# Layer norm, routing and gather of the experts in quarters and on two engines; separate signals in the triangular solve

## The edit

- Layer norm: the scaling is done in four quarters, each followed by its own shift and its own signal. The router and the first projection of the attention layer wait quarter by quarter.
- Router: the products of both token halves and the transposes of the tokens go by quarter. The token banks are ordered by half of the width.
- Gather: ScalarE copies the high parts and the tails, VectorE the low parts; before, ScalarE copied all but the tails. Two weight tiles are rounded at other places in ScalarE's order.
- Gates: their products come ahead of the first up product instead of behind it. The third `up_low` comes ahead of the first hidden step.
- In the first half of an up product each step has its own wait for the hidden step that frees its banks; before, all such waits came first.
- The order of the groups is loaded into the DMA queue's registers one group at a time.
- RWKV: the products for AK of both lanes come before those for RK, in other banks; the masks on RK come after the XT of level 0; `z` and `zt` have signals of their own, as have the updates of `X` and `XT`, and VectorE no longer waits for its own updates.
- In the mLSTM stage five signals become one counter (left out below).

The core of the diff, indentation cut by twelve columns:

```diff
+AK_BANK, RK_BANK = ((4, 5), (7, 2)), ((6, 0), (3, 1))
...
-            for ln, q in lanes:
-                for j in range(4):
-                    lo, k, h2 = 64 * (j % 2), 2 * q + j // 2, j // 2
-                    for o, (l, r) in enumerate((("b", "a"), ("k", "a"), ("b", "r"), ("k", "r"))):
-                        last = mm(bank(4 * ln + 2 * (j % 2) + o // 2, P, (o % 2) * T + h2 * P),
-                                  til[l][lo:lo + 64, k, ts], til[r][lo:lo + 64, k, ts], start=True,
-                                  stop=True)
-                last.then_inc(S("pair_scores"), 1)
+            for r, banks in (("a", AK_BANK), ("r", RK_BANK)):
+                for ln, q in lanes:
+                    for j in range(4):
+                        lo, k, h2 = 64 * (j % 2), 2 * q + j // 2, j // 2
+                        for o, l in enumerate(("b", "k")):
+                            last = mm(bank(banks[ln][j % 2], P, o * T + h2 * P),
+                                      til[l][lo:lo + 64, k, ts], til[r][lo:lo + 64, k, ts], start=True,
+                                      stop=True)
+                    last.then_inc(S("pair_scores"), 1)
...
                     line.next("y_copied")
+                    line.next("rk_ready" if lvl == 1 else "xt_upd")
                     y, xt = RL(ln, "Y"), RL(ln, "XT")
                     if lvl < 6:
                         for c in range(4):
-                            mm(bank(RB[ln]["z"], P, c * P), xt[:, c * P:(c + 1) * P],
-                               y[:, c * P:(c + 1) * P], start=True, stop=True)
+                            last = mm(bank(RB[ln]["z"], P, c * P), xt[:, c * P:(c + 1) * P],
+                                      y[:, c * P:(c + 1) * P], start=True, stop=True)
+                        last.then_inc(S("z_ready"), 1)
                     for c in range(4):
                         last = mm(bank(RB[ln]["zt"], P, c * P), y[:, c * P:(c + 1) * P],
                                   xt[:, c * P:(c + 1) * P], start=True, stop=True)
-                    last.then_inc(S("z_ready"), 1)
+                    last.then_inc(S("zt_ready"), 1)
...
-        pe.wait_ge(S("x_ready"), XR[ph])
         take(f"router{l}")
-        by_token(f"router{l}", 7, 0, 20, 20, 20, ("moe_b", 20 * l)).then_inc(slot_free, 1)
-
-        for tt in range(2):
-            for k in range(KT):
-                last = nc.tensor.transpose(bank(2 * tt + k // 4, P, (k % 4) * P),
-                                           x3[:, k, tt * P:(tt + 1) * P], ident)
-            last.then_inc(S("route_turned"), 1)
+        w = piece(f"router{l}")
+        for b in range(4):
+            x_bank(ph)(b)
+            for k in (2 * b, 2 * b + 1):
+                for tt in range(2):
+                    mm(bank(6 + tt, 20), x3[:, k, tt * P:(tt + 1) * P], w[:, k * 20:(k + 1) * 20],
+                       start=(k == 0), stop=False)
+            if b == 3:
+                for tt in range(2):
+                    last = row_bias(bank(6 + tt, 20), "moe_b", 20 * l, 20)
+                last.then_inc(slot_free, 1)
+            for k in (2 * b, 2 * b + 1):
+                for tt in range(2):
+                    last = nc.tensor.transpose(bank(2 * (k // 4) + tt, P, (k % 4) * P),
+                                               x3[:, k, tt * P:(tt + 1) * P], ident)
+            if b % 2 == 1:
+                last.then_inc(S("route_turned"), 1)
...
+                    pe.wait_ge(S("xg_low" if part else "xg_high"), KT * l + k - 1)
...
+        pe.wait_ge(S("xg_high"), KT * (l + 1))
+        pe.wait_ge(S("xg_low"), KT * (l + 1))
...
+        line.next("gw_ready")
+        for b in range(BLOCKS):
+            for tt in range(2):
+                last = mm(bank(3, 4, b * 4), pick[:, tt * SLOTS + b * P:tt * SLOTS + (b + 1) * P].bitcast(F32),
+                          W(R_AT + 224 + 4 * tt, 4), start=(tt == 0), stop=(tt == 1))
+        last.then_inc(S("route_turned"), 1)
         line.next("xg_ready")
...
             steps = range(M_FIRST[q], M_LAST[q] + 1)
             low = ring_low[INDEX[f"mu{l}.{q}"] % RING]
-            for s in steps:
-                if s >= 2:
-                    pe.wait_ge(S("hid_full"), m0 + s - 1)
             for h in range(2):
                 g = 2 * q + h
                 pe.wait_ge(S("up_split"), 4 * FF_TILES + 2 * PAIRS * l + g + 1)
                 for s in steps:
                     b = M_STEPS[s][1]
+                    if h == 0 and s >= 2:
+                        pe.wait_ge(S("hid_full"), m0 + s - 1)
...
-                gates()
+                line.next("pickT_ready")
...
+        def main_high(k):
+            act.wait_ge(S("gathered"), 2 * KT * l + 2 * k + 1)
+            dst = xg[0][:, 0:4 * D].rearrange("p (b k t) -> p b k t", b=4, t=P)[:, :, k, :]
+            fn(dst, tiles(bank(k % 2), P), ACT.Copy).then_inc(S("xg_high"), 1)
+
+        def tails(half):
+            for part in range(2):
+                act.wait_ge(S("gathered"), 2 * KT * l + 2 * (4 * half + 3) + part + 1)
+                last = fn(xg[part][:, 4 * D + half * 512:4 * D + half * 512 + 512], bank(4 + 2 * part + half),
+                          ACT.Copy)
+            return last
+
+        for half in range(2):
             line.next("route_turned")
-            fn(x_tok[0][:, tt * D:(tt + 1) * D], flat(2 * tt, 2), ACT.Copy).then_inc(S("xtok_rounded"), 1)
-        for k in range(KT):
-            for part in range(2):
-                line.next("gathered")
-                dst = xg[part][:, 0:4 * D].rearrange("p (b k t) -> p b k t", b=4, t=P)[:, :, k, :]
-                fn(dst, tiles(bank(2 * part + k % 2), P), ACT.Copy).then_inc(S("xg_main"), 1)
+            fn(x_tok[0][:, half * D:(half + 1) * D], flat(2 * half, 2), ACT.Copy).then_inc(S("xtok_rounded"), 1)
+        for k in range(4):
+            main_high(k)
+        tails(0)
+        main_high(4)
         line.next("route_in")
         fn(W(R_AT + 96, 10), W(R_AT + 96, 10), ACT.Exp).then_inc(S("route_exp"), 1)
+        main_high(5)
+        up_high(0)
+        main_high(6)
+        main_high(7)
+        tails(1).then_inc(S("xg_ready"), 1)
+        up_high(1)
         line.next("route_turned")
         fn(pickT[:, :], flat(0, 3)[:, 0:BLOCKS * T], ACT.Copy).then_inc(S("pickT_ready"), 1)
-        up_high(0)
-        up_high(1)
+        line.next("route_turned")
+        fn(W(R_AT + 240, 20), bank(3, 20), ACT.Copy).then_inc(S("gslot_copied"), 1)
+        up_high(2)
...
-    done(tt_(x3, x3, over_tiles(RSTD), ALU.mult))
-    for k in range(KT):
-        last = ts_(x3[:, k, :], x3[:, k, :], V("ln_g", at + k), V("ln_b", at + k), ALU.mult, ALU.add)
-        if k % 2 == 1:
-            last.then_inc(S("x_ready"), 1)
+    for b in range(4):
+        done(tt_(x3[:, 2 * b:2 * b + 2, :], x3[:, 2 * b:2 * b + 2, :], over_tiles(RSTD, 2), ALU.mult))
+        for k in (2 * b, 2 * b + 1):
+            last = ts_(x3[:, k, :], x3[:, k, :], V("ln_g", at + k), V("ln_b", at + k), ALU.mult, ALU.add)
+        last.then_inc(S("x_ready"), 1)
...
-                ak, rk = RL(ln, "AK"), RL(ln, "RK")
+                ak = RL(ln, "AK")
                 for par in range(2):
-                    b = 4 * ln + 2 * par
-                    tt_(tiles(ak[:, par * 512:(par + 1) * 512], P), tiles(bank(b), P), strict, ALU.mult)
-                    last = tt_(tiles(rk[:, par * 512:(par + 1) * 512], P), tiles(bank(b + 1), P), incl,
-                               ALU.mult)
+                    last = tt_(tiles(ak[:, par * 512:(par + 1) * 512], P), tiles(bank(AK_BANK[ln][par]), P),
+                               strict, ALU.mult)
                 done(last, "ak_ready")
             for ln in range(2):
                 line.next("lvl_ready")
                 done(tt_(tiles(RL(ln, "XT"), P), tiles(RL(ln, "MTL"), P),
                          ident.unsqueeze(1).broadcast_to([P, 4, P]), ALU.add), "xt_ready")
+            for ln in range(2):
+                line.next("pair_scores")
+                rk = RL(ln, "RK")
+                for par in range(2):
+                    last = tt_(tiles(rk[:, par * 512:(par + 1) * 512], P), tiles(bank(RK_BANK[ln][par]), P),
+                               incl, ALU.mult)
+                done(last, "rk_ready")
             for lvl in range(1, 7):
                 for ln in range(2):
-                    line.next("z_ready")
                     if lvl < 6:
-                        tt_(RL(ln, "X"), RL(ln, "X"), bank(RB[ln]["z"]), ALU.add)
-                    done(tt_(RL(ln, "XT"), RL(ln, "XT"), bank(RB[ln]["zt"]), ALU.add), "x_upd")
+                        line.next("z_ready")
+                        tt_(RL(ln, "X"), RL(ln, "X"), bank(RB[ln]["z"]), ALU.add).then_inc(S("x_upd"), 1)
+                    line.next("zt_ready")
+                    tt_(RL(ln, "XT"), RL(ln, "XT"), bank(RB[ln]["zt"]), ALU.add).then_inc(S("xt_upd"), 1)
...
+        def main_low(k):
+            dve.wait_ge(S("gathered"), 2 * KT * l + 2 * k + 2)
```

(125 more changed lines are left out.)

## The computation

```python
# RWKV-7 mixer, 16 heads of width 64, the recurrence over time
def step(state, inp):
    r_t, w_t, k_t, v_t, ka_t, kb_t = inp
    sa = jnp.einsum('bhvk,bhk->bhv', state, ka_t)
    state = (state * w_t[:, :, None, :] + sa[..., None] * kb_t[:, :, None, :]
             + v_t[..., None] * k_t[:, :, None, :])
    return state, jnp.einsum('bhvk,bhk->bhv', state, r_t)

# second block, two layers: mixer, layer norm, experts, layer norm
h = layer_norm(DEEPNORM_ALPHA * h + y, ln_g[layer, 0], ln_b[layer, 0])
y = hier_moe(h, ...)
h = layer_norm(DEEPNORM_ALPHA * h + y, ln_g[layer, 1], ln_b[layer, 1])

# hier_moe: 4 groups of 4 experts; best group, then the best 2 experts in it
g_logits = (xt @ wr_g + br_g)
e_all = jnp.einsum('nd,gde->nge', xt, wr_e) + br_e
gates = jnp.einsum('nk,nke->ne', e_w, one_hot(expert_id))
h = silu(xc @ wg) * (xc @ wu)          # all experts, hidden width 512 each
out = (h * gates per expert) @ wd
```

## Baseline

| quantity | before |
|---|---|
| median of 3 runs | 2913.64 us |
| the profiled execution's own time | 2914.33 us |
| its span in the trace | 2912.5 us |
| TensorE matmul busy | 2556.1 us (88%) |
| VectorE busy | 1588.6 us (55%) |
| ScalarE busy | 1003.3 us (34%) |
| GpSimd busy | 82.5 us (3%) |
| chain that ended last | PE 80%, DVE 14%, ACT 3%, issue 2%, DMA 1% |
| mean granted TensorE clock | 0.933 of full speed |
| read from memory | 496.33 MB, 171 GB/s over the span |

### Profiler output for the unedited kernel

How to read it: one execution, slowest core, us unless ns; L and a number is a source line. 1 busy time by engine, 2 the same in 40 slices (tenths; PEclk the granted TensorE clock), 3 DMA queues, 4 the chain that set the end, 5 groups by cost and what they waited for, 6 DMA issues and landing times.

```text
span 2912.5 us, 35944 instructions
## 1 busy us (share of the span) xinstructions
PE 2556.1 (88%) x15162; PEld 2208.6 (76%) x15162; DVE 1588.6 (55%) x2189; ACT 1003.3 (34%) x1230; POOL 82.5 (3%) x116
## 2 busy tenths in 40 slices
PE   4998878998998968887999976799998988699997
PEld 3998458998995748875998746577887856577886
DVE  6884257857874253334653143446995044445995
ACT  2332144334332111112332030435773022435773
POOL 0000000000000013220000000000000000000000
PEclk9999889999999969998999977799999989799999
DMA  7884305765772300001653400446994320445992
GB/s 302 321 313 143 116 15 209 292 242 202 290 285 87 130 1 1 1 1 65 232 189 138 151 2 0 188 174 235 371 369 187 126 84 1 188 173 219 369 368 83
DMA packets 47247, 499.70 MB, mean 172 GB/s; under 512 B 4968, under 2 KB 9448, under 8 KB 9840
## 3 DMA queue, kind: packets, MB, share of 16 engines
q1 hardware_dynamic: 42480, 490.52, 44.6%
q10 hardware_dynamic: 4608, 6.89, 0.7%
HBM read 496.33 MB, written 1.06 MB: 171 GB/s over the span
## 4 chain that ended last, share of the span: by engine, by line
PE 80%; DVE 14%; ACT 3%; issue 2%; DMA 1%; POOL 0%; ACTq 0%; DVEq 0%
PE PS L494 25%; PE PS L1005 21%; PE PS L536 12%; PE PS L852 2%; PE PS L459 2%; PE PS L787 1%; DVE ring_low L2078 1%; PE PS L784 1%; PE PS L776 1%; DVE down_low L2084 1%; PE PS L477 1%; PE PS L1104 1%; ACT m_w_down L1441 1%; DMA xT<-x_in 1%; PE PS L624 1%
## 5 line engine op out<-in xcount | busy, mean ns | idle before, releaser
L494 PE MATMUL PS<-x_part_hi,w_up_hi 128*128 128x256 f32 x1408 | 407.4, 289 | 31.1 <-DVE x_part_lo L1612 22.6
L494 PE MATMUL PS<-x_part_hi,w_up_lo 128*128 128x256 f32 x1408 | 403.5, 287 | 0.0
L494 PE MATMUL PS<-x_part_lo,w_up_hi 128*128 128x256 f32 x1408 | 403.3, 286 | 0.0
L2078 DVE TENSOR_TENSOR ring_low<-ring,m_w_up 128x2048 fp32r<-128x2048 f32 x128 | 293.0, 2291 | 187.3 <-ACT m_w_up L1433 187.3
L1433 ACT ACTIVATE m_w_up<-ring 128x2048 fp32r<-128x2048 f32 x128 | 244.9, 1915 | 229.7 <-PE PS L1005 229.7
L494 PEld LDWEIGHTS PS<-x_part_hi,w_up_hi 128*128 128x128 f32 x1408 | 275.7, 196 | 33.6 <-issue 24.1
L1005 PE MATMUL PS<-m_w_up,xg_hi 128*128 128x512 f32 x640 | 257.1, 402 | 42.0 <-DVE work L2092 30.9
L494 PEld LDWEIGHTS PS<-x_part_lo,w_up_hi 128*128 128x128 f32 x1408 | 275.9, 196 | 0.0
L494 PEld LDWEIGHTS PS<-x_part_hi,w_up_lo 128*128 128x128 f32 x1408 | 275.4, 196 | 0.0
L1005 PE MATMUL PS<-ring_low,xg_hi 128*128 128x512 f32 x640 | 254.9, 398 | 0.0
L1005 PE MATMUL PS<-m_w_up,xg_lo 128*128 128x512 f32 x640 | 254.4, 398 | 0.0
(11 more groups left out here) (440 smaller groups left out, 4485.2 us busy)
## 6 DMA issues: line engine op xcount, KB each, us to landing
ring<-stream SPq DMA_DIRECT2D x133, 2048.0 KB, 7.8
ring<-stream SPq DMA_DIRECT2D x88, 1536.0 KB, 6.6
work<-stream SPq DMA_DIRECT2D x48, 1024.0 KB, 7.5
hT<-stream SPq DMA_DIRECT2D x16, 1024.0 KB, 7.2
ring<-stream SPq DMA_DIRECT2D x3, 1152.0 KB, 5.5
const<-const_tables ACTq DMA_DIRECT2D x1, 2336.5 KB, 18.6
work<-bias_scratch ACTq DMA_DIRECT2D x2, 1024.0 KB, 10.3
xT<-x_in ACTq DMA_DIRECT2D x1, 1024.0 KB, 25.4
```

The costliest lines, as they stand in the source:

```text
L494: last = mm(out, w[a][:, lo:lo + P], x[b][:, at:at + T], start=start and i == 0, stop=stop and i == 2, skip_group_check=skip)
L2078: tt_(ring_low[n][:, part], ring[n][:, part], m_w_up[g % 3][:, :].bitcast(F32), ALU.subtract).then_inc(S("up_split"), 1)
```

## On the chip

The kernel now needs 3.0% less time.

| quantity | before | after |
|---|---|---|
| median | 2914.61 us (4 runs, 2913.42 to 2919.40) | 2827.76 us (4 runs, 2826.57 to 2830.39) |
| ratio of runs | | 0.9699, 95% interval 0.9686 to 0.9712 |
| span in the trace | 2912.5 us | 2825.1 us |
| TensorE / VectorE / ScalarE busy | 88% / 55% / 34% | 90% / 57% / 35% |
| chain: TensorE, VectorE, ScalarE, GpSimd | 80, 14, 3, 0% | 83, 11, 2, 1% |

The account below looks back on a forecast made before the run. TensorE was taken to bound almost everywhere, but the changed stages to be chains where it waits for VectorE and ScalarE. Solve 27, expert layers 50 and attention 3 made 80 us, slightly less for overlapping waits: 2838 us (2816 to 2862).

Parts of the forecast that it names:

- Solve, separate signals: Triangular solve: a level falls from 6.24 to about 5.4 us, 17 us over 5 transitions and 4 stages.
- Solve, masks off the path: Triangular solve: four RK mask multiplies of 0.6 to 0.7 us a stage leave the first level's path, about 10 us.
- Run-in, gather 6 to 7 us sooner: Expert layers' run-in: with quartered layer norm and routing by bank, the gather should begin 6 to 7 us sooner.
- From gather to first up 2.5 us sooner, gates included: Expert layers: copies, tails and first split, ending 20.8 us after the gather began, end about 2.5 us sooner, gates included.
- A second copier gives it nothing: Expert layers' gather: it runs at TensorE's own pace, 0.69 us a piece, so a second copier gives no gain.
- Behind the first up product 16 us a layer: Expert layers, behind the first up product: 10 us taken back in the first window and 6 us in the second.
- 16 of 20.3 us: Expert layers, behind first up: of 12.7 and 7.6 us TensorE idle, 10 and 6 us are taken back.
- Attention layer 3 us: Attention layer between the two expert layers: the quartered layer norm gives it 3 us.

## Afterwards

### Why the prediction was right, and which terms were off

The forecast was 2838 us (2816 to 2862), and 2827.76 us were measured. The direction and the main mechanisms held; four terms were mis-sized, one effect was left out, and one reason was wrong. **The main cause of the gain is that TensorE no longer waits for VectorE's order, in two places: behind the first up product of each expert layer (46.3 of 87.4 us by the traces, 4.2 us of it gates that were moved ahead) and in the triangular solve (34.4 us there, 6.7 us of it given back behind it).** The run-in of the two expert layers gave 13.7 us.

- *Solve, separate signals: forecast 17 us.* Right in kind, and 15.1 us in size. A level of the solve went from 6.24 to 5.42 us. In the kernel before with those signals alone a level took 5.42 us as well, and the solve fell from 230.6 to 215.5 us.
- *Solve, masks off the path: forecast 10 us.* Mis-sized: 19.3 us (the solve's 34.4 less the 15.1 us of the signals alone). The forecast counted the four VectorE multiplies of 0.6 us. But the products for AK of a lane now come first as well, so the first mask starts 1.37 us behind the first product instead of 2.93 us, and GpSimd's level tiles start 2.8 us instead of 5.6 us in. From first score product to first `z` product a stage went from 15.3 to 10.8 us in the mean of four, 18 of the 19.3 us. How much of it is the products' order and how much the masks' was not run apart.
- *What was left out: 6.7 us are lost again behind the solve.* The stretch behind it grew from 35.3 to 40.3 us and the next from 467.9 to 469.6 us. With the old solve put back (2851.68 us) both were as before. But with the changed solve and five idle clearings of 6.0 us ahead of it, the stretch was 35.2 us as well, and the kernel's ratio to the one before was 0.9701 (0.9673 to 0.9729) against 0.9699. So the denser solve alone doesn't make the stretch long. In these traces its length goes with how much of the work TensorE does at its lower clock: 68 matmuls took 22.7 us at a mean granted clock of 0.63 and 17.6 us at 0.72 and 0.74. What decides that is not shown: in four kernels with the changed solve and no delay it started at 1062.0 to 1066.1 us, and the stretch was 40.3 us each time. The Trainium skill, "TensorE: Matmul & The Clock Gate", Part 1, states that the hardware watches TensorE's activity in a window that runs free of the program, so that the same instructions can meet it in another phase. The delayed kernel fits that, the four kernels with 40.3 us don't show it.
- *Run-in, gather 6 to 7 us sooner: forecast too much.* It was 3.5 and 4.6 us. The quartered layer norm did let the first product start 3.5 us sooner, but 12 of the 16 transposes now stand ahead of the last router products, on a TensorE near half clock in this stretch (0.22 us a matmul, granted clock 0.58 after and 0.50 before in the second layer): logits were there 18.6 us after that layer norm's start instead of 21.3 us. Layer norm and router order were not put back by themselves; this is read from the two traces.
- *From gather to first up 2.5 us sooner, gates included:* 3.0 and 2.6 us. Right in size, but one reason was wrong. "A second copier gives it nothing" is nearly true of the gather's pace of 0.69 us a piece and not of its end: with all main copies on ScalarE (2836.90 us) 5.4 us were lost in each layer, 2.4 us for the copies and 3.0 us because TensorE went on at half clock after a wait of 2.7 us instead of 0.9 us.
- *Behind the first up product 16 us a layer: forecast too little.* It was 23.4 and 22.9 us. With the waits for the hidden steps alone put back to the head, the kernel took 2850.90 us and 13.4 us a layer were lost; with the gates and the third split also put back it took 2863.89 us, and another 6.6 and 6.3 us went. The step that failed in size was to take part of the idle time in the rows, 16 of 20.3 us, as what there was to gain. Nearly all of it went, the gates' 2.1 us left this stretch too, and the rows show less than a wait costs. A pair took 18.83 us and now takes 17.08 us, 1.75 us less, where the row showed 1.51 us idle: matmuls start 0.23 us apart but are each recorded as 0.39 us long, so the last one's record covers 0.16 us of the wait, and the first one behind the wait is recorded as 0.47 us. The clock gave the changed kernel little here: the first up product's 48 matmuls took 13.2 us before and 12.9 us after, and 11.4 us only with the gates put back behind them in the changed kernel.
- *Attention layer 3 us:* its first product came 3.5 us sooner, but it took 222.4 us against 223.0 us. TensorE's idle time in it fell by 3.5 us, from 24.8 to 21.3 us, and its busy time rose by 2.9 us, from 198.2 to 201.1 us, at a granted clock of 0.92 instead of 0.93. In three of the experiments with the same layer norm and the same attention it took 219.0 to 219.4 us, in two others 222.6 and 223.9 us. So the gain is there, and in half of these kernels it was lost again while TensorE's matmuls took longer.

The errors of size were of opposite sign: too little by 9 us for the masks and 14 us behind the first up, too much by 7 us for the loss behind the solve that it didn't count, 4 us for the run-in, 2 us for the signals and 2 us for the attention layer. That the sum came within 11 us is in good part luck.

The gates had to be moved for the third split to be moved: the third rounded weight tile and the one-hot slot matrix that the gates read start at the same place of the memory (`SW_LOW + 2048 * 2` and `SW_LOW + 4096`). Late gates with an early third split were therefore not tried, nor was a wait for each step with the late third split, since VectorE splits the fourth tile ahead of the third in the old order and the wait at the head is what covers that.

### What to carry to other kernels

Where an engine waits once for several buffers ahead of a long product, give each part of the product its own wait: 12 matmuls ahead of the second wait hid a lag of 1.75 us in every pair, and the order of the engine waited for did not have to change. Give two results of one engine two signals if they are used apart, and put work that the next step doesn't read behind the work that it reads. In a stretch where TensorE is mostly idle, a change in what comes before can move the time by several microseconds without touching the stretch (40.3 to 35.2 us here, by a 6.0 us delay); compare such stretches of equal code before a gain or a loss is credited to the edit.

### What the runs showed of the hardware

- With a delay of 6.0 us ahead of the solve the profiled span was 4.9 us shorter (2820.2 against 2825.1 us, one trace each): the solve-to-projection stretch lost 5.1 us and the next 2.5 us. The four runs with the delay took 2821.8 to 2839.2 us, the four without it 2826.6 to 2830.4 us.
- A wait of 2.7 us of TensorE at the end of the gather was followed by 30 matmuls in 6.4 us at a granted clock of 0.50; behind a wait of 0.9 us the same 30 took 3.4 us at 1.00. The longer wait cost more behind it (3.0 us) than itself (2.4 us more from the gather's start).
- The idle time of a row understates a short wait: 1.51 us idle between matmuls that start 0.23 us apart and are recorded as 0.39 us long was 1.75 us by the period.
- The load of ScalarE's table took 1.28 us, followed the copy ahead of it within 0.02 us and was followed by the next instruction 0.01 us later. The Trainium skill, "ScalarE: Activation LUTs", section "What ACT_TABLE_LOAD costs", puts 1283 ns to the load, as the trace has it, and about 1380 ns to a drain; the latter doesn't show as a gap here.
